# Moving the prompt's compression into the gate projection, and one sum of h to GpSimd

**Profiler page.** How to read it: one execution, slowest core, us unless ns; L and a number is a source line. 1 busy time by engine, 2 the same in 40 slices (tenths; PEclk the granted TensorE clock), 3 DMA queues, 4 the chain that set the end, 5 groups by cost and what they waited for, 6 DMA issues and landing times.

```text
span 2422.5 us, 48921 instructions
## 1 busy us (share of the span) xinstructions
PE 2354.0 (97%) x20326; PEld 2220.0 (92%) x20326; DVE 1178.9 (49%) x2056; ACT 824.4 (34%) x1383; POOL 354.5 (15%) x517
## 2 busy tenths in 40 slices
PE   7999999999999999999979999999999999998997
PEld 7988888888899999999979999999989988867997
DVE  1236111221163344333577777777566666655343
ACT  1125211111242232111344444444455555543222
POOL 2002000592000000110210000000033323313000
PEclk9999999999999999999989999999999999999999
DMA  9986887666644435773444444444533333497222
GB/s 339 348 292 190 268 258 238 205 224 226 215 134 145 132 102 198 230 237 109 131 83 131 131 131 131 131 131 131 153 105 107 104 97 98 156 332 291 89 88 89
DMA packets 401173, 419.69 MB, mean 173 GB/s; under 512 B 21990, under 2 KB 354022, under 8 KB 398578
## 3 DMA queue, kind: packets, MB, share of 16 engines
q1 hardware_dynamic: 384610, 349.70, 46.5%
q0 software_dynamic: 16368, 67.15, 8.3%
HBM read 383.59 MB, written 55.27 MB: 181 GB/s over the span
## 4 chain that ended last, share of the span: by engine, by line
PE 92%; DVE 3%; ACT 1%; DMA 1%; issue 1%; POOL 0%; SPq 0%; ACTq 0%; DVEq 0%; POOLq 0%
PE acc L2470 43%; PE acc L2621 19%; PE acc L2648 8%; PE work L2385 4%; PE work L2674 3%; PE work L2325 3%; PE out_acc L2711 2%; PE work L2740 1%; PE acc L2325 1%; PE acc L2696 1%; PE work L2373 1%; PE acc L2753 1%; DMA block<-in_w_in_b 1%; PE out_acc L2706 1%; PE work L2665 1%
## 5 line engine op out<-in xcount | busy, mean ns | idle before, releaser
L2470 PE MATMUL acc<-h_hi,w_hi 128*128 128x260 f32 x2832 | 581.7, 287 | 2.5 <-DVE w_lo L1575 1.9
L1575 DVE TENSOR_TENSOR w_lo<-raw,w_hi 128x1024 fp32r<-128x1024 f32 (+1 forms) x220 | 272.5, 1239 | 624.6 <-ACT w_hi L1146 624.5
L2470 PE MATMUL acc<-h_hi,w_lo 128*128 128x260 f32 x2832 | 570.7, 283 | 0.0
L2470 PE MATMUL acc<-h_lo,w_hi 128*128 128x260 f32 x2832 | 570.0, 283 | 0.0
L1146 ACT ACTIVATE w_hi<-raw 128x1024 fp32r<-128x1024 f32 (+1 forms) x220 | 231.0, 1051 | 784.5 <-PE acc L2470 773.5
L2470 PEld LDWEIGHTS acc<-h_hi,w_hi 128*128 128x128 f32 x2832 | 436.1, 189 | 29.0 <-issue 27.6
L2470 PEld LDWEIGHTS acc<-h_hi,w_lo 128*128 128x128 f32 x2832 | 436.9, 189 | 0.0
L2470 PEld LDWEIGHTS acc<-h_lo,w_hi 128*128 128x128 f32 x2832 | 436.8, 189 | 0.0
L1908 DVE TENSOR_TENSOR block_lo<-block,block_hi 128x1024 fp32r<-128x1024 f32 x168 | 205.5, 1224 | 112.0 <-ACT block_hi L1388 111.7
L1388 ACT ACTIVATE block_hi<-block 128x1024 fp32r<-128x1024 f32 x168 | 177.6, 1057 | 202.1 <-DVE block L1943 64.5
L2621 PE MATMUL acc<-t_hi,block_hi 128*128 128x260 f32 x768 | 217.2, 283 | 2.5 <-DVE block_lo L1908 2.1
(11 more groups left out here) (412 smaller groups left out, 3496.9 us busy)
## 6 DMA issues: line engine op xcount, KB each, us to landing
ada<-in_w_ada SPq DMA_DIRECT2D x192, 512.0 KB, 4.8
block<-in_w_in_b SPq DMA_DIRECT2D x96, 512.0 KB, 4.6
raw<-in_w_in_a SPq DMA_DIRECT2D x64, 512.0 KB, 4.9
raw<-in_w_kv SPq DMA_DIRECT2D x48, 512.0 KB, 3.8
raw<-in_w_out_a SPq DMA_DIRECT2D x32, 512.0 KB, 3.8
raw<-in_w_in_b SPq DMA_DIRECT2D x32, 512.0 KB, 4.5
raw<-in_w_out_b SPq DMA_DIRECT2D x32, 512.0 KB, 3.6
pages_early<-in_cache_k_cmp SPq DMA_DIRECT2D x32, 256.0 KB, 4.2
```

Source lines behind the costliest of these rows:

```text
L1575: V.tensor_tensor(LO[j % 2][:, :, 0:n], RAW[j][:, :, 0:n], HI[j % 2][:, :, 0:n].bitcast(F32), ALU.subtract).then_inc(lo_ready, 1)
L2470: last = mm_(out[half][0:n, 0:HT], part[slot][:, kk, cols_], src[:, k, half * HT:(half + 1) * HT], start=(first and part is HI and src is ...
```

**Starting point.**

| | before |
|---|---|
| median of 3 runs | 2418.9 us (2417.57 to 2421.56) |
| span of the profiled execution | 2422.5 us |
| PE busy | 2354.0 us (97%) |
| DVE busy | 1178.9 us (49%) |
| ACT busy | 824.4 us (34%) |
| POOL busy | 354.5 us (15%) |
| chain that ended last, by engine | PE 92%, DVE 3%, ACT 1%, DMA 1%, issue 1% |

**Computes.**

```python
def compress(rows, pe, w1, w2):
    ...
    flat = blocks.transpose(0, 1, 3, 2, 4).reshape(B, n_sub - 1, N_KV, CMP_LEN * HEAD_DIM)
    return jax.nn.silu(flat @ w1) @ w2

def nsa_mixer(h, qpos, ctx, w_in, w_out, rel_bias, prompt_mode):
    B, T = h.shape[:2]
    proj = h @ w_in
    q = proj[..., :D_ATT].reshape(B, T, N_KV, GROUP_REP, HEAD_DIM)
    z = proj[..., D_ATT:(1 + N_BRANCH) * D_ATT].reshape(B, T, N_BRANCH, N_HEADS, HEAD_DIM)
    gates = jax.nn.sigmoid(proj[..., (1 + N_BRANCH) * D_ATT:].reshape(B, T, N_BRANCH, N_HEADS))
    o_cmp, p_cmp = compressed_branch(q, qpos, ctx['kc'], ctx['vc'], rel_bias)
    ...
```

**Change tried.** The second layer of the prompt's compression is issued between the second and the third quarter of the gate projection, and the value part is written into another PSUM bank (`S[2]` for `O`). VectorE copies both results later, behind the third remainder of the gate weights. The third and last of the sums counted behind `h_ready` (`b22 - b21`, 128 partitions x 2080 elements) is formed by GpSimd instead of VectorE. ScalarE's sigmoid of the gates waits for the compression's products as well.

```diff
@@ GpSimd
             last.then_inc(s_cz, 1)
+            pool.wait_ge(t_sums, 3)
+            b21, b22 = X[:, 8:KT, 0:HT], X[:, 8:KT, HT:T]
+            nc.gpsimd.tensor_tensor(b21, b22, b21, ALU.subtract).then_inc(t_sums, 1)
             pool.wait_ge(cout, 18)
@@ ScalarE
             act.wait_ge(w_used, 4 * (Q_G + 1))
+            act.wait_ge(cw2, 18)
             for half in range(2):
@@ VectorE
-                    V.tensor_copy(flat(VCP[:, :, :]), O[0:NCMP, :]).then_inc(cout, 1)
+                    V.tensor_copy(flat(VCP[:, :, :]), S[2][0:NCMP, :]).then_inc(cout, 1)
...
             apply(1)
-            compress_out(16)
             lo(Q_G, 0)
             lo(Q_G, 1)
-            compress_out(17)
...
             V.tensor_tensor(b22, b22, t1, ALU.subtract).then_inc(t_sums, 1)
             lo(Q_G, 2)
-            dve.wait_ge(t_sums, 3)
-            V.tensor_tensor(b21, b22, b21, ALU.subtract).then_inc(t_sums, 1)
+            compress_out(16)
+            compress_out(17)
             lo(Q_G, 3)
             t_lo(0)
@@ TensorE
                 pe.wait_ge(csr, n + 1)
-                wait(pe, cout, n)
+                if not prompt:
+                    wait(pe, cout, n)
+                elif kv == 0:
+                    pe.wait_ge(cout, 16)
...
-                        last = mm_(O[0:NCMP, P * g:P * g + P], hid[1][:, NCMP * g:NCMP * g + NCMP], W2[1][:, :], start=True, stop=True)
+                        last = mm_(S[2][0:NCMP, P * g:P * g + P], hid[1][:, NCMP * g:NCMP * g + NCMP], W2[1][:, :], start=True, stop=True)
...
             hidden(17, 1, VCF, W1P, True, 3)
-            second(16, 0, CSILP, True)
-            second(17, 1, CSILP, True)
+            pe.wait_ge(csr, 18)
 
             for j in range(4):
+                if j == 2:
+                    second(16, 0, CSILP, True)
+                    second(17, 1, CSILP, True)
                 pe.wait_ge(lo_ready, 4 * Q_G + j + 1)
```

More of the change, by code:

```diff
@@ L1966, in _ @@
             dve.wait_ge(h_ready, 3 * KT)
-            b21, b22 = X[:, 8:KT, 0:HT], X[:, 8:KT, HT:T]
+            b22 = X[:, 8:KT, HT:T]
             t1, t3 = X[:, 0:8, 0:HT], X[:, 0:8, HT:T]
```

**Effect.** Run time stayed within half a per cent, up by 0.14%.

| | before | after |
|---|---|---|
| median, 15 runs of each side by side | 2420.5 us (2416.91 to 2424.23) | 2423.78 us (2421.49 to 2427.32) |
| ratio, 95% interval | | 1.0014 [1.0008, 1.0021] |
| median in a second comparison, 21 and 11 runs | 2422.15 us | 2424.2 us |
| ratio, 95% interval | | 1.0007 [0.9998, 1.0016] |
| span of the first profiled execution | 2422.5 us | 2423.2 us |

The change made the kernel about 2 to 3 us slower: 3.3 us in the first comparison, 2.1 us in the second, whose interval by itself still includes no change. The odd line is VectorE's: it lost an operation of 2.32 us and is busy 2.4 us longer. The timeline of VectorE in the changed kernel, from 1200 to 1270 us, shows where; its rows answer to those of VectorE in the earlier trace rows.

The account below looks back on a forecast made before the run. The prediction took the gate projection's end to set the chain: a start 0.6 us earlier against perhaps 0.9 us of small products, ending 0 to 0.6 us later. Likeliest was no change, 2419 us, range 2416 to 2422.

Parts of the forecast that it names:

- the sum on GpSimd would be harmless: Sum of h on GpSimd: estimated 4.5 us for 2080 columns, done by about 1231, far ahead of its first reader.
- The ten small products: Between second and third quarter of the gate projection: perhaps 0.9 us together at full clock, no longer filling a gap.
- the projection start 0.6 us earlier: Gate projection: without the 0.28 us copy the weight remainder is ready sooner, start near 1220.5 instead of 1221.12.
- VectorE wouldn't keep the 2.32 us: VectorE sheds the sum, but moved copies wait for the small products until near 1229; next remainder again ready about 1230.
- the projection's end sets the chain: Behind the gate projection: second block's rounding and VectorE wait for its end, which barely moves, 0 to 0.6 us later.
- slower case: Projection end 1 us later pushes gate stores into block loads, lengthening their wait some 5 us: 2425 us; slower, chance 0.05.
- within 0.2%: Whole kernel: likeliest no change, 2419 us; chance 0.87, against 0.08 for faster by over 0.2%.

**Why the prediction was wrong.**

**The outcome and its cause.** The forecast was no change, 2419 us with a range of 2416 to 2422. Measured were 2423.78 us, 1.0014 [1.0008, 1.0021] times before, and 1.0007 [0.9998, 1.0016] in a second comparison. The main cause is that the gate projection ends 2.8 us later, and the block products behind it run 2.8 us later; times here are counted from the start of VectorE's last two remainders of h (the origin), ahead of which the kernels don't differ. Two parts make it up. With the sum of h put back on VectorE alone, the first addition of the block products still came 1.0 us late, and the time was 1.0009 [1.0000, 1.0019] times before. With the sum alone on GpSimd it came 1.2 us late, at 1.0010 [1.0001, 1.0019]. Both together cost 2.8 us, 0.6 more than the two parts. The rows show why they don't simply add: with the copies no longer ahead of it, VectorE reached the third weight remainder 0.64 us earlier, had to wait 0.22 us for ScalarE's rounding, and the sum started in this gap; TensorE then waited 1.67 us for the third remainder. With the copies in their old place the remainder came first, the fourth one ran into the sum, and TensorE waited 0.83 us. With both taken out, but with the new PSUM bank and the late copies kept, the first addition came 0.4 us earlier than before, at 0.9994 [0.9985, 1.0003].

**That the sum on GpSimd would be harmless was wrong.** This is the step that failed. The forecast costed the sum by GpSimd's own time (4.5 us estimated, 4.64 measured) and by when it was needed, and let VectorE run freely beside it. But VectorE's third weight remainder, which started 0.14 us after the sum, took 5.05 us instead of 0.69 and ended 0.55 us after the sum did; TensorE then waited 1.67 us for it in the middle of the projection. In the kernel with the sum alone moved, the remainder came 0.03 us first: it took 0.69 us, the sum took 5.20 instead of 4.64 us, and the next remainder ran into it (2.89 us). With the sum cut into eight instructions the remainder took 1.08 us. So in these rows whichever of the two starts first keeps the other out until its instruction ends. One piece of the eight is an exception: it began 0.22 us ahead of a remainder that took its usual 0.67 us, and was itself kept out for four VectorE instructions in a row (6.00 us); why is open. The Trainium skill, page "SBUF — State Buffer", section "Who interferes with whom", says: "A DVE instruction with two SBUF inputs contends with a GpSimd instruction that reads SBUF". In the same section it says of who has to wait: "Issue order, not op shape, decides who blocks." The remainder (weights minus their rounded part) and the sum are such a pair, and the 5.05 us agree with both sentences; the 6.00 us piece doesn't fit the second. The profile shows this hold-up as busy time of VectorE and not as a wait: no row names GpSimd.

The trace of the kernel before had the same sign. An earlier stage runs sums on GpSimd beside weight remainders of 128x1024, of which the usual one takes 1.22 us. These are VectorE's and GpSimd's timelines there, from 448 to 475 us:

```profile
466.27 1.23 DVE L1575 TENSOR_TENSOR w_lo<-raw,w_hi 128x1024 fp32r<-128x1024 f32 x1 [5.44 <-ACT w_hi L1146]
473.22 2.19 DVE L1575 TENSOR_TENSOR w_lo<-raw,w_hi 128x1024 fp32r<-128x1024 f32 x1 [5.72 <-ACT w_hi L1146]
```

```profile
465.59 1.45 POOL L953 TENSOR_SCALAR window_sum<-window_sum 128x496 f32<-128x496 f32 x1
...
473.05 1.29 POOL L954 TENSOR_TENSOR y<-window_sum,y 128x512 f32<-128x512 f32 x1
474.42 1.90 POOL L945 TENSOR_TENSOR window_sum<-y 128x511 f32<-128x511 f32 x1
```

The remainder at 473.22 meets a GpSimd sum that began 0.17 us earlier and takes 2.19 us; the next GpSimd sum then takes 1.90 us where others of its kind take 1.04. The remainder at 466.27 began 0.68 us into a GpSimd product with a constant, which reads one operand from SBUF, and took its usual 1.23 us. Three more of this kind, at 514.88, 521.82 and 549.59, took 1.23 us too. On this point the first quoted sentence of the Trainium skill is wider than these rows: a GpSimd instruction with two operands held the remainder up, one with a single operand didn't.

**The ten small products were mis-sized.** The forecast let the projection start 0.6 us earlier and gave the products "perhaps 0.9 together at full clock", so that the end would move by 0 to 0.6 us. Measured: the start came 0.36 us earlier (2.26 us after the origin, 2.62 before), since the first remainder still waits for ScalarE's rounding; the products took 1.37 us (1228.83 to 1230.20), with the granted clock at 1.00 in that stretch. The eight value products took 1.06 us there and 1.03 us in the kernel before, where the granted clock was 0.96 already, so there was next to nothing to shrink. Net 1.0 us, which is what the kernel with the sum on VectorE showed. The terms for the changed kernel, with the wait for the long remainder: -0.36 + 1.37 + 1.67 = 2.68 of the 2.80 us; the other 0.12 us have no row of their own.

**That VectorE wouldn't keep the 2.32 us was right, but not for the reason given.** The copies were to wait for the products, and the fourth remainder to be ready as late as before. The copies did come late, but because the third remainder ended only at 1231.82; the products had ended 1.6 us earlier. And the fourth remainder was ready 14.0 us after the origin where it had been ready after 11.6.

**That the projection's end sets the chain was right for the changed kernel.** The rounding that waits for it moved by 2.80 us, the first addition by 2.80 us. With the sum alone on GpSimd it wasn't so: there that rounding waited for VectorE. Behind the second pair both kernels take 448.38 and 448.37 us to the last block remainder, so what is lost by then isn't won back in the block products. How much of the 2.8 us reaches the second pair varies by execution: counted from the same origin its first addition came at 59.87 and 57.94 us in two profiles of the kernel before, and at 59.61 and 62.48 us in two of the changed one. The means differ by 2.1 us, near the 2.1 and 3.3 us by which the medians differ. That this variation comes from the loads behind the gate stores is likely but was not tried. The forecast's slower case, 2425 us, was an end 1 us later that lengthens the wait for these loads by 5 us. Its time lies near the measured one by luck: TensorE's wait ahead of the second pair was 8.41 and 6.45 us before and 5.42 and 8.04 us after, so it didn't grow; the end itself came 2.8 us later.

**The range was too narrow.** It was laid around one median of three runs, 2418.9 us; in the later comparisons the same kernel before had medians of 2420.5, 2422.06 and 2422.15 us. That alone used up the upper half of the range. The forecast of "within 0.2%", given 0.87, holds for the ratio of 1.0014, though the upper end of its interval lies just outside.

**What to carry to other kernels.**

Work handed to GpSimd isn't off VectorE's path if both read two operands from SBUF at the same time: look at which VectorE instruction will start while the GpSimd one runs, and who waits for it. One long GpSimd instruction holds VectorE up for its whole rest, short ones only for a piece, while the pieces themselves can be kept out for long. And before small products are moved out of a wait, see whether the wait was there for another reason too: here TensorE had to wait for the first weight remainder anyway, and products in that gap cost nothing.

**What was not expected of the hardware.**

- An order of 0.1 us decides who loses: with the sum 0.14 us ahead the remainder took 5.05 us; with the remainder 0.03 us ahead it took 0.69 us, and the sum 0.56 us more than its 4.64.
- Cut into eight, the same GpSimd sum took 11.36 us instead of 4.64, and 6.00 us of these went to one piece that found no turn beside four VectorE instructions in a row; a 128x2080 remainder among the four took 2.31 us, as without it.
- Block loads issued near the twelve gate stores landed late; that the stores are the cause was not tried. This is the view of transfers, with count, size and the median time from issue to landing; first the kernel before from 1236 to 1252 us, then the same kernel from 1300 to 1700 us:

```profile
block<-in_w_in_b SPq DMA_DIRECT2D x3, 512.0 KB, 16.1
gd_scr<-gates_T POOLq DMA_DIRECT2D x12, 0.1 KB, 8.3
```

```profile
block<-in_w_in_b SPq DMA_DIRECT2D x79, 512.0 KB, 4.6
```
